# The key rows of each sequence's last tile: from the key columns' PSUM banks in place of a second projection

## The diff under test

For prompt tiles, the projections of k (m 12 to 15) now come ahead of those of q (8 to 11), in slots 26 to 29 of the stage. In the four last tiles of the prompts the second projection of k goes. Instead, after ScalarE has copied a k bank to bf16, VectorE transposes the same bank by 32x32 blocks into `ya[:, c, :]`, and the bank is free after that. SyncE, in the order that it issues the weight loads, stores each transposed column group in slots 30 to 33 with four DMAs of 64 KB (16 a tile), in which each contiguous run is 32 floats, 128 bytes. The first write of the attention's result into `ya` waits for these stores. The sample tile keeps its second projection.

```diff
--- before.py
+++ after.py
@@ -35,7 +35,7 @@
 NDIR = 34
 SS1, R1, SS2, R2, SS3, R3, SSA, SL0, RL, SCA = (0, 4, 8, 12, 16, 20, 24, 28, 32, 36)
 T1C, T2C, T3C, TAC, TLC, RS, SQL = (40, 44, 48, 52, 56, 60, 68)
-IN_ORDER = {"p": [0, 1, 4, 5, 2, 3, 6, 7, 8, 9, 10, 11, 12, 13, 14, 15],
+IN_ORDER = {"p": [0, 1, 4, 5, 2, 3, 6, 7, 12, 13, 14, 15, 8, 9, 10, 11],
             "s": [8, 9, 10, 11, 12, 13, 14, 15, 0, 1, 4, 5, 2, 3, 6, 7]}
 
 
@@ -99,8 +99,8 @@
         put(18 + i if prompt else 16 + i + 4 * (i >= 8), "in", m)
     for b in range(T["nb"]):
         put(34 + b if prompt else 24, "v", b)
-        if T["last"]:
-            put(19 + b if prompt else 24, "k", b)
+        if T["kind"] == "s":
+            put(24, "k", b)
     if prompt:
         for m in range(4):
             put(39 + 4 * m, "sqA", m)
@@ -193,12 +193,13 @@
     tiles = tiles_of(NSEQ, SEQ, NS, DSEQ)
     J = len(tiles)
 
-    BLK, UN, GRP, KV, LAST = [0], [0], [0], [0], [0]
+    BLK, UN, GRP, KV, KR, LAST = [0], [0], [0], [0], [0], [0]
     for T in tiles:
         BLK.append(BLK[-1] + T["nb"])
         UN.append(UN[-1] + len(units_of(T, NS)))
         GRP.append(GRP[-1] + (8 if T["kind"] == "p" else 2))
         KV.append(KV[-1] + (T["nb"] if T["last"] else 0))
+        KR.append(KR[-1] + 16 * (T["last"] and T["kind"] == "p"))
         LAST.append(LAST[-1] + T["last"])
     GW = [8 * sum(T["last"] * T["nseg"] for T in tiles[:j]) for j in range(J + 1)]
     units = [units_of(T, NS) for T in tiles]
@@ -290,6 +291,7 @@
     order += [(mpos[m_loads[i - NMW][1]], 0, i, ("m", i)) for i in range(NMIX, len(m_loads))]
     order += [(mpos[m_loads[i][1]] - 2, 0, i, ("mkeep", i)) for i in range(NMIX)]
     mixing_at = {divmod(mpos[m_loads[i - NMW][1]], NSLOTS): i for i in range(NMW, NMIX)}
+    order += [(p * NSLOTS + 30 + c, 4, c, ("krows", p, c)) for p in range(J - 1) if tiles[p]["last"] for c in range(4)]
     order += [(xload_at[1, b] - NSLOTS // 2, -1, b, ("x", b)) for b in range(tiles[1]["nb"])]
     slot0 = xload_at[J - 1, 0] - 5
     order += [(slot0 + 5, -2, 0, ("state",))]
@@ -512,7 +514,7 @@
         f_taken = [sem("f_taken%d" % i) for i in range(4)]
         m_filled = [sem("m_filled%d" % i) for i in range(3)]
         m_taken = [sem("m_taken%d" % i) for i in range(3)]
-        p_pv, p_dn = sem("p_pv"), sem("p_dn")
+        p_pv, p_dn, a_kc, s_kr = sem("p_pv"), sem("p_dn"), sem("a_kc"), sem("k_rows")
         a_sq1, a_ucb, a_gsq, a_e1, a_e2, a_tg, a_sqrt, a_sqA, a_sq2, a_tanh, a_sq3, a_cv = (
             sem("a_" + n) for n in ("sq1", "ucb", "gsq", "e1", "e2", "tg", "sqrt", "sqA", "sq2", "tanh", "sq3", "cv"))
         d_xs1, d_cv, d_iu, d_gl, d_b, d_scan, d_yl, d_rc, d_fin, d_ssl, d_yab, d_xs2, d_y, d_ck, d_tail, d_st = (
@@ -521,6 +523,7 @@
             sem("g_" + n) for n in ("t1", "r1", "hist", "g1", "g2", "hp", "y2", "rl", "sql", "ta", "sa", "sca", "t2",
                                     "r2", "t3", "r3", "z", "w", "si", "yl"))
 
+        turned_k = lambda T: T["kind"] == "p" and T["last"]
         held = lambda i: hT[:, 2 + 4 * i:6 + 4 * i, :].rearrange("p r c -> p (r c)")
         fplace = lambda i: held(i) if i < NFW else fw[:, i % NFW, :]
         uv = lambda T, c: upre[:, c, 0:T["nseg"] * (3 + T["L"])].rearrange("p (s l) -> p s l", s=T["nseg"])
@@ -882,8 +885,11 @@
                     a.activation(out=qT[64:128, 2 * c + 1, TS], in_=psM[t][64:128, TS],
                                  func=AF.Copy).then_inc(m_taken[t], 1)
                 else:
-                    a.activation(out=kT[:, c, T["woff"]:T["woff"] + T["ntok"]], in_=psM[t][:, TS],
-                                 func=AF.Copy).then_inc(m_taken[t], 1)
+                    i = a.activation(out=kT[:, c, T["woff"]:T["woff"] + T["ntok"]], in_=psM[t][:, TS], func=AF.Copy)
+                    if turned_k(T):
+                        i.then_inc(a_kc, 1)
+                    else:
+                        i.then_inc(m_taken[t], 1)
 
             def rows(p, T, which, b):
                 nr, t = T["nr"], bank((which, p, b))
@@ -1101,6 +1107,14 @@
                     v.scalar_tensor_tensor(out=V4, in0=uv(T, c)[:, :, k:k + L], scalar=CW(k, c), in1=V4, op0=ALU.mult,
                                            op1=ALU.add).then_inc(d_cv, 1)
 
+            def key_rows(p, T, m):
+
+                c, t = m - 12, bank(("in", p, m))
+                if c == 0:
+                    v.wait_ge(d_yab, BLK[p])
+                v.wait_ge(a_kc, 4 * LAST[p] + c + 1)
+                v.transpose(out=ya[:, c, :], in_=psM[t][:]).then_inc(m_taken[t], 1)
+
             def gelu(p, T, c):
                 TS = slice(0, T["ntok"])
                 v.wait_ge(a_tg, 4 * p + c + 1)
@@ -1164,8 +1178,10 @@
                 v.wait_ge(p_pv, UN[p] + u + 1)
                 v.reciprocal(out=r, in_=ov[:, :, 64]).then_inc(d_rc, 1)
                 v.wait_ge(d_rc, g + 1)
-                if T["last"]:
-                    v.wait_ge(s_k, 16 * KV[p + 1])
+                if turned_k(T):
+                    v.wait_ge(s_kr, 16 * KR[p + 1])
+                elif T["last"]:
+                    v.wait_ge(s_k, 16)
                 v.tensor_tensor(out=ya[0:nq, b, hg * 256:(hg + 1) * 256].rearrange("p (h d) -> p h d", h=4),
                                 in0=ov[:, :, 0:64], in1=r.unsqueeze(2).to_broadcast([nq, 4, 64]),
                                 op=ALU.mult).then_inc(d_fin, 1)
@@ -1208,6 +1224,8 @@
                             scale(("t1", p, x[0]), R1, g_r1, BLK[p] + x[0] + 1, d_xs1, xnew(p, x[0]), T["nr"], x[0])
                         elif kind == "t1":
                             gained(("t1", p, x[0]), actT, gains[:, 0, :], T["nr"], x[0])
+                        elif kind == "in" and x[0] >= 12 and turned_k(T):
+                            key_rows(p, T, x[0])
                         elif kind == "conv":
                             conv(p, T, x[0])
                         elif kind == "gelB":
@@ -1295,7 +1313,7 @@
                 if T["last"]:
                     wait_taken(g, (which, p, b))
                     if T["kind"] == "p":
-                        dst = (prompt_v if which == "v" else prompt_k)[T["s"]][b * 128:(b + 1) * 128, :]
+                        dst = prompt_v[T["s"]][b * 128:(b + 1) * 128, :]
                     else:
                         dst = (sample_v if which == "v" else sample_k)[:, :]
                     g.dma_start(out=dst, in_=kvst(T, which, b)).then_inc(s_k if which == "k" else s_v, 16)
@@ -1464,7 +1482,8 @@
             for b in range(4):
                 g.wait_ge(s_y[b], 16 * (J if b == 0 else J - 1))
             g.wait_ge(s_tail, 16 * 8 * (LAST[J - 1] + (NS + 1) // 2))
-            g.wait_ge(s_k, 16 * KV[J])
+            g.wait_ge(s_k, 16)
+            g.wait_ge(s_kr, 16 * KR[J])
             g.wait_ge(s_v, 16 * KV[J])
 
         @block.sync
@@ -1513,6 +1532,13 @@
                     elif kind == "k" and p == min(q for q in range(J) if (q, kind, i) in mslot):
                         sp.wait_ge(s_cast[cast_no[kind, i]], 16)
                     sp.dma_start(out=mw[:, x[0] % NMW, :], in_=scratch((kind, i))).then_inc(s_m[x[0] % NMW], 16)
+                elif what == "krows":
+                    p, c = x
+                    wait_taken(sp, ("in", p, 12 + c))
+                    for gr in range(4):
+                        f0 = 128 * c + 32 * gr
+                        sp.dma_start(out=prompt_k[tiles[p]["s"]][:, f0:f0 + 32].rearrange("(b j) i -> j b i", j=32),
+                                     in_=ya[32 * gr:32 * gr + 32, c, :].rearrange("j (b i) -> j b i", i=32)).then_inc(s_kr, 16)
                 elif what == "x":
                     b, r0 = x[0], tiles[1]["row0"] + x[0] * 128
                     sp.dma_start(out=X[:, 1, b, :], in_=xp[r0:r0 + 128, :]).then_inc(s_x1[b], 16)
```

## What the kernel has to compute

```python
xn = rms_norm(x, norm_mix)
u, g, q, k, v = split(xn @ w_in)          # w_in: 1024 x (512 | 512 | 512 | 512 | 512)
...                                       # conv, RG-LRU and gelu gate on u and g
y_att = attend(q, k, v)                   # own chunk of 64 and the 8 chunks before it, 8 heads of 64
x = x + concat(rms_norm(y_lru), rms_norm(y_att)) @ w_out
x = x + (silu(rms_norm(x) @ w_gate) * (rms_norm(x) @ w_up)) @ w_down
...
p_k.append(k[:, T - 512:])                # the last 512 rows of k, float32, rows by features
p_v.append(v[:, T - 512:])
```

## Where the time went without the edit

| | |
|---|---|
| Time, median of 3 runs | 3377.44 us (3270.83 to 3781.53) |
| Profiled execution, span of its slowest core | 3287.1 us (the cores: 3249.2 to 3287.1) |
| Mean granted TensorE clock of its cores | 0.975 to 0.986 |
| TensorE matmul, busy | 3097.1 us (94%) |
| VectorE, busy | 1614.8 us (49%) |
| ScalarE, busy | 1463.8 us (45%) |
| GpSimd, busy | 859.0 us (26%) |
| DMA, mean rate | 173 GB/s |
| Longest waits of TensorE in total | 33.3 us for VectorE's scaled rows (8 times), 25.6 us for fw loads (15 times) |

### One profiled run, no edit

The page is one execution under the profiler, slowest core; times in us unless marked ns, Lnnn a source line. Parts: engine busy times, 40 slices in busy tenths (PEclk is TensorE's granted clock), DMA queues, the critical chain, the costliest instruction groups (busy, mean ns, idle before and its releaser), DMA issues.

```text
span 3287.1 us, 58413 instructions; the slowest of 8 cores (3249.2 to 3287.1 us)
## 1 busy us (share of the span) xinstructions
PE 3097.1 (94%) x17964; PEld 1534.0 (47%) x18298; DVE 1614.8 (49%) x2422; ACT 1463.8 (45%) x2671; POOL 859.0 (26%) x1476
## 2 busy tenths in 40 slices
PE   5599899999999999999999999999999999999985
PEld 2244445454444545444444545445454544445443
DVE  4344354555546464554646455553645555454432
ACT  4235254362626345273625536263534626354241
POOL 5213222241312122141223223131322313132131
PEclk9888999999999999999999999999999999999997
DMA  9989985866565464665556474555647465563975
GB/s 166 165 181 174 196 193 118 215 167 168 163 179 174 125 209 132 194 180 163 173 156 200 123 208 145 169 176 159 199 127 216 136 179 168 161 189 102 273 221 188
DMA packets 198153, 569.45 MB, mean 173 GB/s; under 512 B 21528, under 2 KB 61024, under 8 KB 197856
## 3 DMA queue, kind: packets, MB, share of 16 engines
q1 hardware_dynamic: 123488, 431.60, 46.7%
q0 software_dynamic: 73056, 133.27, 16.7%
q10 hardware_dynamic: 1312, 0.81, 0.1%
HBM read 524.65 MB, written 68.24 MB: 180 GB/s over the span
## 4 chain that ended last, share of the span: by engine, by line
PE 87%; DMA 5%; issue 3%; ACT 2%; DVE 1%; POOL 1%; SPq 0%; ACTq 0%; DVEq 0%; POOLq 0%
PE psF L649 36%; PE psF L665 16%; PE psM L683 13%; PE psM L802 7%; PE psM L695 4%; PE psM L733 3%; DMA fw<-wsc 3%; PE psO L761 2%; PE psM L626 2%; PE psM L737 2%; PE psM L704 1%; DMA mw<-w_out 1%; PE psM L786 0%; DMA X<-x_prompt 0%; DVE X L1064 0%
## 5 line engine op out<-in xcount | busy, mean ns | idle before, releaser
L649 PE MATMUL psF<-ffnT,fw 128*128 128x512 bf16 (+1 forms) x5593 | 1281.2, 377 | 34.9 <-DMA fw<-wsc 25.6
L649 PEld LDWEIGHTS psF<-ffnT,fw 128*128 128x128 bf16 x5744 | 548.2, 99 | 650.8 <-issue 75.9
L665 PE MATMUL psF<-fw,hT 128*128 128x512 bf16 (+1 forms) x2772 | 652.3, 381 | 15.4 <-DMA fw<-wsc 5.2
L683 PE MATMUL psM<-actT,mw 128*128 128x512 bf16 (+1 forms) x2121 | 497.1, 374 | 14.9 <-DMA mw<-w_in 5.2
L665 PEld LDWEIGHTS psF<-fw,hT 128*128 128x128 bf16 (+1 forms) x2860 | 271.7, 98 | 336.1 <-issue 51.7
L845 ACT ACTIVATE scr<-psF 128x512 f32<-128x512 f32 (+1 forms) x374 | 214.0, 572 | 454.3 <-PE psF L649 452.6
L1056 DVE SCALAR_TENSOR_TENSOR hT<-scr,psF 128x512 bf16<-128x512 f32 (+1 forms) x374 | 247.0, 660 | 260.1 <-PE psF L649 223.5
L1050 DVE SCALAR_TENSOR_TENSOR scr<-scr,psF 128x512 f32<-128x512 f32 (+1 forms) x374 | 245.0, 655 | 222.1 <-ACT scr L845 221.6
L964 ACT ACTIVATE pT<-psM 128x512 bf16<-128x512 f32 x464 | 252.4, 595 | 204.1 <-PE psM L737 193.1
L683 PEld LDWEIGHTS psM<-actT,mw 128*128 128x128 bf16 x2176 | 208.7, 99 | 266.5 <-issue 41.4
L1251 POOL TENSOR_SCALAR st<-st 128x1 f32<-128x1 f32 (+1 forms) x195 | 50.3, 258 | 1040.8 <-ACT xsb L997 538.4
(11 more groups left out here) (168 smaller groups left out, 3431.6 us busy)
## 6 DMA issues: line engine op xcount, KB each, us to landing
fw<-wsc SPq DMA_DIRECT2D x502, 512.0 KB, 5.8
mw<-wsc SPq DMA_DIRECT2D x234, 512.0 KB, 6.0
y_prompt<-X POOLq DMA_DIRECT2D x64, 512.0 KB, 7.9
tmp<-x_prompt POOLq DMA_DIRECT2D x56, 512.0 KB, 7.0
X<-x_prompt POOLq DMA_DIRECT2D x56, 512.0 KB, 5.3
wsc<-fw SPq DMA_DIRECT2D x27, 512.0 KB, 9.9
fw<-wsc SPq DMA_DIRECT2D x32, 256.0 KB, 3.3
wsc<-mw SPq DMA_DIRECT2D x14, 512.0 KB, 10.2
```

What stands on the lines that cost most here:

```text
L649: i = pe.matmul(psF[t][:, TS], lhsT=wv[:, f % 2, k, :], rhs=ffnT[:, k, TS], start=(k == 0), stop=(k == 7))
L665: i = pe.matmul(psF[t][0:nr, :], lhsT=hT[:, kf, b * 128:b * 128 + nr], rhs=wv[:, kf % 4, :], start=(kf == 0), stop=(kf == NF - 1))
L683: i = pe.matmul(psM[t][:, TS], lhsT=wv[:, m % 2, k, :], rhs=actT[:, k, TS], start=(k == 0), stop=(k == 7))
```

## Measured

The edit hardly moved the run time (-0.24%).

The changed kernel took 0.9976 of the time before (95% interval 0.9965 to 0.9986), measured side by side: about 8 us of 3,265 to 3,270. Its median was 3263.97 us of 19 runs (3257.71 to 3805.47). The kernel before, run again beside it, had a median of 3287.49 us of 19 runs (3265.91 to 3781.53). A program on all eight cores has some executions in which the cores of one die get a lower clock; they stand in the medians and the upper ends, and the ratio leaves them out. So neither 3287.49 nor the 3377.44 us of the first three runs can be set against 3263.97 us as a gain.

What follows compares the result with a forecast made beforehand. It took TensorE to bound the kernel where the change acts. Its terms, -27.7 + 3 + 5 + 12, about -8 us from 3270.8 us, gave 3262 us, between 3226 and 3345, with chance 0.77 within 2%.

Steps and rivals of the forecast that it cites:

- What bounds the kernel: Where the change acts, TensorE is busy 3097.1 of 3287.1 us; work taken from it counts almost in full.
- the forecast term: In the four last tiles, 16 removed k-projection blocks of 1.73 us each on TensorE: 27.7 us less.
- The order of q and k: Ahead of the scores, the last projection needs two ScalarE copies, not one: 0.3 us in each of 16 tiles, 5 us.
- The 128-byte stores: In each last tile, 8,192 runs at 40 ns take 20 us of all engines; VectorE waits, TensorE loses 3 us, 12 in all.
- The rival in which a packet costs 100 ns: Last tiles: 51 us of all engines, weights queued behind, 20 to 30 us stall each; slower by over 2% had chance 0.18.
- The transposes: 16 added on VectorE, 0.7 to 1.9 us each; VectorE has room and three PSUM banks rotate: 3 us in all.
- the base: The whole kernel's starting time for the sum: 3270.8 us, the fastest run before.

## Afterwards

### Why the time came out where it did, and which terms were wrong

The change made the kernel 8 us faster (ratio 0.9976, interval 0.9965 to 0.9986), not the 28 us that the removed TensorE work is worth, because putting k ahead of q in all 16 prompt tiles costs TensorE 15 to 19 us. With nothing changed but the order, the kernel before took 1.0045 of its time (1.0027 to 1.0062), 15 us more, and TensorE's stage of an ordinary tile grew from 188.8 to 190.0 us, which is 19 us over 16 tiles. With the order kept only in the four last tiles, where the stores need it, the changed kernel went from 0.9976 to 0.9924 (0.9899 to 0.9948), 17 us faster.

The prediction forecast 8 us less than the 3270.8 us of the fastest run then known, at 3262 us, for a kernel that took 3263.97 us. That it came so close is luck: two errors of its sum cancel. Point by point:

- **What bounds the kernel.** It said that TensorE does and that work taken from it counts almost in full. Right: with the second projection left out and nothing in its place, the kernel took 0.9893 of the time (0.985 to 0.9936), 21 to 49 us less, and its stage of a last tile went from 197.3 to 190.3 us; the forecast term was 27.7 us, 16 blocks of 1.73 us, or 6.9 us for each last tile.
- **The order of q and k, charged 5 us: wrong, 15 to 19 us.** The prediction saw the second ScalarE copy of a q bank, but looked for its cost only at the first attention scores, and took half a copy, 0.3 us, for each tile. The copies stand ahead of something nearer: in those slots ScalarE also has the gate activations of two groups of channels and the ucb copy (u after its convolution, in bf16) that the next gate matmuls need. In an ordinary tile of the changed kernel TensorE waits there 0.90 us for ucb and then 0.60 us for the bank of which the second half of q was being copied, where the kernel before waits 0.17 us. Over the run the idle time ahead of the gate matmuls is 29.4 us, and was 10.5 us on a core with all records. With one copy of 128 partitions instead of two of 64, in the changed order, that place is back at 0.16 us, the ordinary tile at 188.8 us, and the kernel at 0.9903 (0.9869 to 0.9936). The step that failed is that a longer ScalarE step was followed to one consumer, and not to the next wait on ScalarE in TensorE's order.
- **The 128-byte stores, charged 12 us: wrong, nothing that can be measured.** The prediction took 40 ns a packet from another queue and reckoned 20 us of all 16 DMA engines in each last tile. That queue's packets are not small ones alone: they average 617 bytes (0.81 MB in 1,312), and 128 of them have 4,096. The 128-byte packets of the changed kernel took 13.7 ns on average, which for 8,192 of them is 7 us of the 16 engines. It also had the last stores issued about where the last k column was copied before, with VectorE waiting for them 2 to 8 us. They were issued by 663.7 us in the first prompt's last tile and had landed by 670.5 us, 7 us before the attention's first write, at 677.58, into the place that they read; VectorE waited for none. With runs of 2 KB in place of 128 bytes the ratio was 0.9993 (0.9966 to 1.002), and with no such stores at all 0.9981 (0.9958 to 1.0004), both like the changed kernel's 0.9976. The rival in which a packet costs 100 ns and the weights queue behind it, ending near 3345 us, did not come about.
- **The transposes, charged 3 us: too low, about 6 us.** Each took 0.71 to 0.72 us, the lower end of the 0.7 to 1.9 us given. They hold VectorE a little longer than that, as it waits for ScalarE's copy of the bank first (1.82 us ahead of the first one; 11.3 us over the run). A last tile's stage on TensorE takes 190.3 us with the second projection left out and nothing in its place, the order adds 1.2 us, and the changed kernel's takes 192.9 us: 1.4 us remain, 6 us for four tiles. Without the stores it is 193.1 us, so it isn't they. TensorE waits there 0.6 us longer for ucb than with the order alone (1.5 against 0.9 us), and in one more place, 0.6 us for a bank of which q was being copied; both waits are for ScalarE and not for VectorE. That the transposes delay ScalarE's work is the likely cause; no run took them out alone.

These terms sum to about -3 us (-28 + 19 + 6), and 8 us less were measured. The difference lies in the stages at the start and the end, which vary by over 10 us between the cores of one execution, or in the ratios' intervals; it stays open.

One more step failed in the forecast: the base. It was summed from the fastest run before, 3270.8 us, and given as a time beside a median of 3377.44 us. Against that median 3262 us is a gain of 3.4%, which nothing in the sum supports. The sum itself, 7.7 us less, is a change of 0.24%, and 0.24% was measured.

### What to carry to other kernels

When steps of one engine are swapped, charge the longer one at the very next wait of the bottleneck for that engine, in every tile in which the order holds, and not only at the step's own consumer. Where a reorder is needed in a few tiles only, keep it to those: here that took the ratio from 0.9976 to 0.9924. And a small number that was right in sum is not yet an explanation; each term can be measured by itself, and here two of four were off by 10 us or more. Where whole runs leave an interval wider than the term, the length of one stage in the trace can resolve it: here 1.2 and 1.4 us in 190.

### What was not expected of the hardware

- Short DMA packets were cheaper than the 40 ns that the other queue suggested. In the changed kernel's trace the 33,024 packets of 128 bytes on the first queue took 13.7 ns on average and 13 ns in the middle (core 7; 13.2 to 15.1 ns on the eight cores), and its 4,096-byte packets 220 ns. The whole queue's share of the DMA engines can't show this: it is 45.3% there and 44.9% in the kernel without these stores, but 45.0% to 47.1% across the cores of the changed kernel alone. In the Trainium skill, "DMA: Bandwidth & Descriptors", section "Why small descriptors are slow (HBM only)", the per-packet penalty is a fixed overhead of about 3 cycles on top of one cycle for each 32 bytes; at the 850 MHz of the section "Where 436 GB/s comes from" that is an estimate of 8 ns for 128 bytes. The trace's 13.7 ns is well above that estimate, and the measured number is the one to reckon with.
- A ScalarE copy of 64 partitions by 512 takes as long as one of 128 by 512: 0.59 us for each half of a q bank in the changed kernel, and 0.60 us for the whole bank where one copy was left. Splitting the copy of a bank by partitions doubles its price here, 1.18 us and not 0.60. The Trainium skill, "ScalarE: Activation LUTs", section "What ACT_TABLE_LOAD costs", has the engine at one element per cycle and lane, with which these numbers agree.
